# A decoder layer on eight cores: weight slabs laid out contiguously, a third norm sum and the last down product reordered, the first unit mixed anew

**Profiler page.** One profiled execution on the slowest core, in us unless ns is written; L12 is line 12 of the kernel. 1 busy time (PEld: TensorE's weight loads), 2 busy tenths in 40 slices (PEclk: granted clock), 3 DMA queues, 4 the chain that ended last, 5 costly groups with the idle time before them and its releaser, 6 DMA issues.

```text
span 2321.5 us, 40934 instructions; the slowest of 8 cores (2289.9 to 2321.5 us)
## 1 busy us (share of the span) xinstructions
PE 2213.3 (95%) x15452; PEld 1468.7 (63%) x15452; DVE 782.3 (34%) x1726; ACT 553.3 (24%) x1262; POOL 201.0 (9%) x190
## 2 busy tenths in 40 slices
PE   4999999999999999999999989999999999999995
PEld 3655656666666666666666656666666666666663
DVE  4734536465444433422223531131113111311145
ACT  3423233336445534211111211000010000001054
POOL 0000000000000010212210000110001000100010
PEclk9997899999999999999999989999999999999997
DMA  9655545575655556798898437576657766666565
GB/s 218 191 71 126 96 105 114 116 122 133 118 85 106 82 84 91 76 110 98 92 112 128 58 46 78 64 92 76 77 58 83 77 70 71 80 79 76 62 81 148
DMA packets 394256, 223.39 MB, mean 96 GB/s; under 512 B 140080, under 2 KB 389568, under 8 KB 391744
## 3 DMA queue, kind: packets, MB, share of 16 engines
q0 software_dynamic: 328624, 132.21, 52.2%
q1 hardware_dynamic: 65440, 88.56, 12.7%
HBM read 317.69 MB, written 35.26 MB: 152 GB/s over the span
## 4 chain that ended last, share of the span: by engine, by line
PE 92%; DVE 3%; DMA 2%; issue 1%; ACT 0%; DVEq 0%; POOL 0%; ACTq 0%; POOLq 0%; SPq 0%
PE ps L548 53%; PE ps L749 18%; PE ps L571 10%; PE ps L740 5%; DMA arena<-w_in 2%; PE ps L678 1%; PE ps L688 1%; DVE arena L1314 1%; PE ps L618 1%; PE ps L667 0%; PE ps L636 0%; PE ps L626 0%; PE ps L665 0%; DVE arena L1058 0%; PE ps L559 0%
## 5 line engine op out<-in xcount | busy, mean ns | idle before, releaser
L548 PE MATMUL ps<-arena 128*128 128x346 bf16 (+2 forms) x8144 | 1275.7, 317 | 6.5 <-DMA arena<-w_in 5.7
L548 PEld LDWEIGHTS ps<-arena 128*128 128x128 bf16 x8144 | 795.5, 98 | 440.8 <-issue 25.7
L749 PE MATMUL ps<-arena 128*128 128x346 bf16 (+4 forms) x2880 | 428.0, 312 | 5.9 <-DVE arena L1336 4.3
L749 PEld LDWEIGHTS ps<-arena 128*128 128x128 bf16 x2880 | 281.4, 98 | 153.5 <-issue 9.2
L571 PE MATMUL ps<-arena 128*128 128x256 bf16 (+1 forms) x2176 | 269.5, 280 | 2.1 <-DMA arena<-w_in 2.1
L1336 DVE TENSOR_TENSOR arena<-arena,ps 128x348 bf16<-128x348 f32 (+1 forms) x132 | 68.1, 516 | 546.6 <-PE ps L548 546.6
L1023 ACT ACTIVATE arena<-ps 128x348 f32<-128x348 f32 (+1 forms) x132 | 60.8, 461 | 790.7 <-PE ps L548 790.7
L571 PEld LDWEIGHTS ps<-arena 128*128 128x128 bf16 (+1 forms) x2176 | 209.4, 100 | 44.3 <-issue 15.8
L1296 DVE TENSOR_TENSOR arena<-arena,ps 128x346 f32<-128x346 f32 (+4 forms) x240 | 123.7, 516 | 265.0 <-PE ps L749 265.0
L740 PE MATMUL ps<-arena 128*128 128x346 bf16 (+1 forms) x768 | 118.9, 310 | 1.5 <-DVE arena L1153 1.5
L1288 DVE TENSOR_TENSOR arena<-ps,arena 128x346 f32<-128x346 f32 (+1 forms) x96 | 49.8, 519 | 204.3 <-PE ps L740 200.9
(11 more groups left out here) (112 smaller groups left out, 1300.7 us busy)
## 6 DMA issues: line engine op xcount, KB each, us to landing
arena<-w_in POOLq DMA_DIRECT2D x24, 1024.0 KB, 13.4
arena<-w_fd POOLq DMA_DIRECT2D x32, 704.0 KB, 9.3
arena<-w_in POOLq DMA_DIRECT2D x40, 512.0 KB, 11.6
arena<-w_fg POOLq DMA_DIRECT2D x20, 1024.0 KB, 12.7
arena<-w_fu POOLq DMA_DIRECT2D x20, 1024.0 KB, 16.4
arena<-sr SPq DMA_DIRECT2D x64, 256.0 KB, 2.9
rs<-arena SPq DMA_DIRECT2D x64, 256.0 KB, 3.2
arena<-xoT SPq DMA_DIRECT2D x16, 520.0 KB, 8.8
```

Source lines behind the costliest of these rows:

```text
L548: ins = pe.matmul(o, lhsT=wv[:, kt, c0:c0 + m], rhs=h[:, kt, :], start=kt == 0, stop=kt == KT - 1)
L749: ins = pe.matmul(o, lhsT=wv[:, kt, (nt % 2) * 128:(nt % 2) * 128 + 128], rhs=MT[:, kt, t0:t1], start=kt == 0, stop=kt == nk - 1)
```

**Timings so far.**

| what | value |
|---|---|
| time before | 2327.44 us median of 3 runs (2304.2 to 2331.01) |
| the profiled execution | 2323.02 us, span of its slowest core (core 3) 2321.5 us |
| TensorE busy in the span | 2213.3 us, 95% |
| VectorE, ScalarE, GpSimd busy | 782.3, 553.3, 201.0 us |
| core 3 / core 5: span, mean granted clock | 2321.5 us, 0.975 / 2289.9 us, 0.991 |
| core 3, 160 to 180 us: granted clock | 0.81 (core 5: 1.00) |
| core 3, 0 to 40 and 40 to 80 us: TensorE busy | 10.05 and 31.97 us |
| core 3, 2280 to 2322 us: TensorE busy, rate of the DMA | 13.81 us, 203 GB/s |
| last down product, groups of 448 columns: 176 products in 16 groups | 34.8 us |

**Reference program.**

```python
# per token: x -> mixer -> FFN -> final norm   (D_MODEL 2048, D_FF 5632)
h = rmsnorm(x, norm_mix)
qa, ka, va, gdown, ga, qb, kb, vb, gb, mg = split(h @ w_in)        # 11280 columns
o_a = gated_linear_attention(qa, ka, va, log_sigmoid(gdown @ w_gla_gate_up + b)/16)   # 4 heads
o_b = retention(rotary(qb), rotary(kb), vb)                                            # 4 heads
y_a = (rmsnorm_head(o_a) * silu(ga)) @ w_gla_up
y_b = (layernorm_head(o_b) * silu(gb)) @ w_ret_up
x = x + (sigmoid(mg[0]) * y_a + sigmoid(mg[1]) * y_b) @ w_out
h = rmsnorm(x, norm_ffn)
x = x + (silu(h @ w_ffn_gate) * (h @ w_ffn_up)) @ w_ffn_down
y = rmsnorm(x, norm_final)
# returned: y for 4 x 2048 prompt tokens and 128 sample tokens, and the new recurrent states
```

**Modification.** The host lays every weight slab out so that a partition's part is one contiguous row of up to 16 KB, and each slab is one transfer. In the second norm, the sum of the third block is formed after the first four FFN products (gate and up, two halves, block 0) instead of before them; ScalarE's rstd and VectorE's normalisation move with it. The last down product goes block by block over all 16 row tiles; its last four slabs go to a place of their own (LAST, over the FFN input that is no longer read), since each slab is now wanted by all three blocks, and the sums and stores of the final norm follow the new order. In the first unit the narrow gate products (GD) move to its end, and some halves of K and Q move beside earlier or later token tiles.

```diff
+REC = [(q, k) for k in range(8) for q in (("V", "K", "Q", "G") if UNITS[k][0] else ("V", "QK", "G"))]
...
     half = lambda q, b, d: (q, 0, b, d)
     beside = {3: [half("K", 2, 0)], 4: [half("K", 2, 1)], 5: [half("Q", 2, 0)], 6: [half("Q", 2, 1)], 7: [half("K", 3, 0)],
-              8: [half("K", 3, 1), ("GD", 2)], 9: [half("Q", 3, 0)], 10: [half("Q", 3, 1)], 11: [half("K", 4, 0)], 12: [half("K", 4, 1)],
-              13: [half("Q", 4, 0), ("GD", 3)], 14: [half("Q", 4, 1)], 15: [("GD", 4)], 16: [half("K", 0, 0)]}
+              8: [half("K", 3, 1)], 9: [half("Q", 3, 0)], 10: [half("Q", 3, 1)], 11: [half("K", 4, 0)], 12: [half("K", 4, 1)],
+              13: [half("K", 0, 0)], 14: [half("K", 0, 1)], 15: [half("Q", 4, 0)], 16: [half("Q", 4, 1)]}
     out = [("X", 0)]
     for i in range(17):
         out.append(("N", i))
...
         if i:
             out.append(("V", 0, i + 7 if i < 10 else i - 10))
         out += beside.get(i, [])
-    return out + [("V", 0, 7), half("K", 0, 1), half("K", 1, 0), half("K", 1, 1), ("GD", 0), ("GD", 1)]
+    return out + [("V", 0, 7), ("GD", 2), half("K", 1, 0), half("K", 1, 1), ("GD", 3), ("GD", 0), ("GD", 4), ("GD", 1)]
...
 def last_order():
 
-    return [(nt, b) for nt in range(8) for b in range(3)] + [(nt, b) for b in range(3) for nt in range(8, 16)]
+    return [(nt, b) for b in range(3) for nt in range(16)]
...
         group(("O", nt, b), eight, ("O", nt // 2))
         if nt == 13 and b:
             group(("R2", b - 1), eight)
-    group(("R2", 2), eight)
     for f in range(4):
         for j in range(6):
             slab(("FG", f, j), 1)
...
             for q, b in ffn_order(f, j):
                 group(("FG", f, j, q, b), eight, ("FG", f, j))
                 group(("FU", f, j, q, b), eight, ("FU", f, j))
+                if (f, j, q, b) == (0, 0, 1, 0):
+                    group(("R2", 2), eight)
         for cg in range(8):
-            slab(("FD", f, cg), 1)
+            if f < 3 or cg < 4:
+                slab(("FD", f, cg), 1)
         for nt, b in (last_order() if f == 3 else [(nt, b) for nt in range(16) for b in range(3)]):
             group(("FD", f, nt, b), eight, ("FD", f, nt // 2))
-            if f == 3 and nt == 9 and b:
+            if f == 3 and nt == 1 and b:
                 group(("RF", b - 1), eight)
     group(("RF", 2), eight)
     return gt, st
...
-    w_in = din("w_in", [D, IN_W]); w_gup = din("w_gup", [16, 512])
-    w_aup = din("w_aup", [1024, D]); w_bup = din("w_bup", [1024, D]); w_out = din("w_out", [D, D])
-    w_fg = din("w_fg", [D, DFF]); w_fu = din("w_fu", [D, DFF]); w_fd = din("w_fd", [DFF, D])
+    w_rec = din("w_rec", [28, 128, 4096]); w_gd = din("w_gd", [128, 256]); w_gup = din("w_gup", [16, 512])
+    w_ma = din("w_ma", [16, 128, 4096]); w_mu = din("w_mu", [16, 128, 2048]); w_out = din("w_out", [8, 128, 4096])
+    w_fg = din("w_fg", [4, 128, 22528]); w_fu = din("w_fu", [4, 128, 22528]); w_fd = din("w_fd", [4, 8, 128, 2816])
...
+    LAST = [Hv(O_HTO + i * 5632, 2816) for i in range(4)]
...
-            wv = slab(slab_key, nk * 256).rearrange("p (k n) -> p k n", k=nk)
+            if key[:2] == ("FD", 3) and nt >= 8:
+                w.wait_ge(last_in[nt // 2 - 4], 16)
+                wv = LAST[nt // 2 - 4].rearrange("p (k n) -> p k n", k=nk)
+            else:
+                wv = slab(slab_key, nk * 256).rearrange("p (k n) -> p k n", k=nk)
...
             columns(("O", nt, b), ("O", nt // 2), KT, nt, b)
             if nt == 13 and b:
                 column_sums(("R2", b - 1), b - 1, acc_at[b - 1])
-        column_sums(("R2", 2), 2, acc_at[2])
         for f in range(4):
             for j in range(6):
                 ncols = 256 if j < 5 else 128
...
                     w.wait_ge(h2_ready, 16 * (b + 1))
                     features(("FG", f, j, q, b), wg, q * 128, 128, HT[:, :, t0:t1])
                     features(("FU", f, j, q, b), wu, q * 128, 128, HT[:, :, t0:t1])
+                    if (f, j, q, b) == (0, 0, 1, 0):
+                        column_sums(("R2", 2), 2, acc_at[2])
             emptied_of(("FU", f, 5, 0, 2))
             for nt, b in (last_order() if f == 3 else [(nt, b) for nt in range(16) for b in range(3)]):
                 columns(("FD", f, nt, b), ("FD", f, nt // 2), 11, nt, b)
-                if f == 3 and nt == 9 and b:
-                    column_sums(("RF", b - 1), b - 1, 48 + 24 + 8 * b)
+                if f == 3 and nt == 1 and b:
+                    column_sums(("RF", b - 1), b - 1, 48 + 16 * b)
         column_sums(("RF", 2), 2, 96)
...
-        rstd(("R2", 2), 2)
         past = []
         for f in range(4):
             for j in range(6):
...
                         w.wait_ge(emptied[gt.bank[past[r - 2]]], gt.use[past[r - 2]] + 1)
                     past.append(ku)
                     act.activation(out=FT[r % 2][:, 0:t1 - t0], in_=o, func=AF.Silu).then_inc(emptied[gt.bank[key]], 1)
+                    if (f, j, q, b) == (0, 0, 1, 0):
+                        rstd(("R2", 2), 2)
         for nt, b in last_order():
             squares(("FD", 3, nt, b), nt, b)
             w.wait_ge(sq_ready, sq[0])
             xs = X1T[:, nt, FBL[b][0]:FBL[b][1]]
             act.activation(out=xs, in_=xs, func=AF.Copy, scale=CST[:, C_NFIN + nt:C_NFIN + nt + 1]).then_inc(xw_ready, 1)
-            if nt == 9 and b:
+            if nt == 1 and b:
                 w.wait_ge(h2_ready, 48)
                 rstd(("RF", b - 1), b - 1)
         rstd(("RF", 2), 2)
...
-        norm_columns(2, C_NFFN, HT, 3, h2_ready)
         r = 0
         for f in range(4):
             for j in range(6):
...
                     w.wait_ge(emptied[gt.bank[kg]], gt.use[kg] + 1)
                     dve.tensor_tensor(out=MT[:, j * 2 + q, t0:t1], in0=FT[r % 2][:, 0:n], in1=gemm(ku)[:, 0:n], op=ALU.mult).then_inc(emptied[gt.bank[ku]], 1)
                     r += 1
+                    if (f, j, q, b) == (0, 0, 1, 0):
+                        norm_columns(2, C_NFFN, HT, 3, h2_ready)
...
-            w.wait_ge(xw_ready, 24 + 8 * (b + 1))
+            w.wait_ge(xw_ready, 16 * (b + 1))
...
-            if b == 1 and nt >= 12:
-                final_norm(0, nt - 12)
-            elif b == 2 and nt in (12, 14):
-                final_norm(1, nt // 2 - 6)
+            if b == 1 and 4 <= nt < 8:
+                final_norm(0, nt - 4)
+            elif b == 2 and nt in (5, 8, 11, 14):
+                final_norm(1, nt // 3 - 1)
         add_squares(*order[47], FBL)
-        final_norm(1, 2)
-        final_norm(1, 3)
...
-            if name in ("GD", "Q", "K", "V", "G"):
-                br, h = UNITS[key[1]] if name != "GD" else (0, 0)
-                n = 16 if name == "GD" else 256
-                base = {"GD": GD, "Q": QB + h * 256, "K": KB + h * 256, "V": (VB if br else VA) + h * 256, "G": (GB if br else GA) + h * 256}[name]
-                v = RING[s][:, 0:KT * n].rearrange("p (k n) -> p k n", k=KT)
-                pool.dma_start(out=v, in_=cols(w_in, base, n, KT)).then_inc(ring_in[s], 16)
-            elif name == "QK":
-                h = UNITS[key[1]][1]
-                v = RING[s].rearrange("p (k n) -> p k n", k=KT)
-                pool.dma_start(out=v[:, :, 0:128], in_=cols(w_in, QA + h * 128, 128, KT)).then_inc(ring_in[s], 16)
-                pool.dma_start(out=v[:, :, 128:256], in_=cols(w_in, KA + h * 128, 128, KT)).then_inc(ring_in[s], 16)
+            if name == "GD":
+                pool.dma_start(out=RING[s][:, 0:256], in_=w_gd).then_inc(ring_in[s], 16)
             elif name == "MA":
-                v = RING[s].rearrange("p (k n) -> p k n", k=KT)
-                pool.dma_start(out=v[:, :, 0:128], in_=cols(w_in, MG + key[1] * 128, 128, KT)).then_inc(ring_in[s], 16)
-                pool.dma_start(out=v[:, :, 128:256], in_=cols(w_in, MG + D + key[1] * 128, 128, KT)).then_inc(ring_in[s], 16)
+                pool.dma_start(out=RING[s], in_=w_ma[key[1]]).then_inc(ring_in[s], 16)
             elif name == "MU":
-                v = RING[s][:, 0:2048].rearrange("p (k n) -> p k n", k=8)
-                pool.dma_start(out=v[:, :, 0:128], in_=cols(w_aup, key[1] * 128, 128, 8)).then_inc(ring_in[s], 16)
-                pool.dma_start(out=v[:, :, 128:256], in_=cols(w_bup, key[1] * 128, 128, 8)).then_inc(ring_in[s], 16)
+                pool.dma_start(out=RING[s][:, 0:2048], in_=w_mu[key[1]]).then_inc(ring_in[s], 16)
             elif name == "O":
-                v = RING[s].rearrange("p (k n) -> p k n", k=KT)
-                pool.dma_start(out=v, in_=cols(w_out, key[1] * 256, 256, KT)).then_inc(ring_in[s], 16)
+                pool.dma_start(out=RING[s], in_=w_out[key[1]]).then_inc(ring_in[s], 16)
             elif name in ("FG", "FU"):
-                n = 256 if key[2] < 5 else 128
-                v = RING[s][:, 0:KT * n].rearrange("p (k n) -> p k n", k=KT)
-                pool.dma_start(out=v, in_=cols(w_fg if name == "FG" else w_fu, key[1] * 1408 + key[2] * 256, n, KT)).then_inc(ring_in[s], 16)
```

(53 more changed lines are left out.)

**Outcome.** Change in run time: -0.94%.

The kernel with the change took 2302.74 us (median of 15 runs, 2285.19 to 2312.08) against 2326.42 us for the kernel before, timed beside it: a ratio of 0.9906 with a 95% interval of 0.9876 to 0.9935, about 22 us.

What follows compares the result with a forecast made beforehand. TensorE, busy for 95% of the span, was taken as the bound, with gains only where it idles or its clock is low. 6 + 3 + 9 + 11 = 29 us off 2327 gave 2298; predicted 2297 us, between 2266 and 2317.

Steps and rivals of the forecast that it cites:

- Second norm: At the second norm's ones products: the third sum, now behind four FFN products, is hidden by them; 9 us gained.
- End: Last down product: blocks 0 and 1 leave under the next block's products and two sums stop waiting; 11 us gained.
- Start: Head of the first unit: contiguous rows lessen a slab's engine time, shared with the token tiles; 6 us gained.
- bytes read as the limit: Case for the weight slabs: if bytes read limit, engine time falls only about a fifth (218 against 300 GB/s).
- Small weight waits: TensorE's small waits for weights, placed after the start of the kernel: 3 us gained.
- The way it might have been slower: Last down product, block 0: six slabs at one per 9.3 us stall TensorE some 30 us, ending at 2328 us.

**Why the prediction was right in sum and wrong at the start.**

The forecast was 2297 us, 29 to 30 us under the time before, from four terms; the kernel took 2302.7 us, about 22 us less by the ratio. Two terms were right to a microsecond or so, in part by luck, and two came to nothing.

**The main cause** is the order of TensorE's work around the two norms; nearly all of the gain depends on it. On the mean of eight cores the stretch from the second norm's first sum to the last down product fell by 10.1 us, and the stretch from there to the end by 11.6 us. With the third sum of the second norm alone put back ahead of the FFN, the first stretch was 891.2 us again, as before the change (891.5). With the old order of the last down product alone put back, the second stretch was 109.5 us again (109.4 before). The contiguous weights alone gave a ratio of 1.000 (0.997 to 1.003), the new order of the first unit alone 1.0015 (0.9986 to 1.0045). With all the new orders and the weights in their natural shape, 9.9 of the 10.1 us and 7.9 of the 11.6 were there; the other 3.7 us need both the order and the layout.

**Second norm: 9 us forecast, 10.1 measured.** The step was that four FFN products hide the wait of 8.6 us for the last block's squares. They do: TensorE reaches the ones product with nothing to wait for, and only 1.4 us of a wait for the normalised block remain, 7.2 us less. The other 2.9 us were not in the sum; the row that goes with them is the clock, granted at 0.84 in the 10 us behind the long wait (59 matmuls, with that sum alone put back) and at 1.00 at that place after the change (68 matmuls). By the rows that is about 2 us, an estimate; it was read from the windows, not isolated by a run. So the term came out near 9 because a wait that was not seen (1.4 us) was outweighed by a gain of the clock that was not seen either.

**End: 11 us forecast, 11.6 measured.** The step was that two blocks leave under the next block's products and that two sums stop waiting. The stores are right: the last ones land in 4.0 us instead of 11.2, and 4.4 us are gone behind TensorE's last down product. One of the two sums stopped waiting (5.3 us to 0.3), since VectorE no longer normalises block 0 right ahead of it. That the other would stop too is a step that failed: its wait grew (4.1 us to 6.0), as VectorE now makes four normalisations of block 1 among the last block's squares, and not two. TensorE's own part fell by 7.2 us, 2.2 more than that one wait; most of these go with the clock, granted at 0.82 behind the old order's long wait and at 1.00 at that place after the change, where 212-column products take 0.092 us instead of 0.110 (about 2 us by the rows, an estimate). So the term is right in size by luck: one wait that did not go was made up for by a clock that was not in the sum.

**Start: 6 us forecast, 0.6 measured.** The failed step is that a slab's lighter transfer would give its engine time to the token tiles. The engines' time did come free: in the first 75 us the weight queue took 26.7% of the sixteen engines instead of 41.4%. But the same 3.23 MB of weights and 11.8 MB of the rest arrived in it, and TensorE waited 33.5 us of the first 60 instead of 32.2. With the contiguous weights alone the first unit ended 2.3 us earlier, and the new order of the first unit alone ended it 1.6 us later. With half of the bytes of the first three slabs left out, at the same number of packets, it ended 10.2 us earlier (one run), and the token tile at the head of the chain, issued at 2.4 us before any slab had landed, took 6.5 us less to land. So the start is limited by the bytes that have to arrive, not by the packets that carry them; a part of the 10.2 us may run through the fourth token tile, which the program releases only when the second slab has landed. The forecast allowed for bytes read as the limit only by a smaller relief, about a fifth of a slab's engine time (its own 218 against 300 GB/s make it over a quarter). The relief was larger than that, from 52.2% to 32.0% of the engines' time over the whole kernel, and it still brought no gain at the start. The weights are read as float32, so 3.23 MB written are 6.5 MB read, and with the other 11.8 MB that is 18.3 MB in 75 us, 244 GB/s per core with eight cores loading at once. The Trainium skill (page "HBM Reference", section "Specifications (TRN2)") gives a core about 358 GB/s when both cores of a pair stream. The rate here, a mean that takes in the pauses between transfers, stays under that, though single slices of 1.9 us in it reach 406 GB/s of bytes written (core 2 after the change); no run here shows which part of the path is the limit.

**Small weight waits: 3 us forecast, none measured.** The forecast put these waits after the start. On core 3 TensorE had only two, of 5.7 and 2.1 us, and both lie in the first 62 us, so the term counted the start a second time. They did go (7.2 us on the mean of the eight cores), but the waits for token tiles grew from 30.2 to 38.1 us. A wait that is replaced by the next one in the queue is not a gain.

**The way it might have been slower**, a stall of about 30 us when six slabs are wanted in a row, was real but small. With the natural layout under the new order TensorE did wait for those slabs, and the last down product took up to 87.5 us instead of 79.4, depending on the core; the mean loss of the stretch to the end was 3.7 us. It was overestimated because the landing time of a transfer (9.3 us) was taken as the time between two of them, while several are under way together: on the worst core the slabs took 24.5 us to land in the median, and yet the waits for them came to 5.4 us. With the contiguous layout the stall is gone. Beside the 2.3 us in the first unit, that is the one place where the layout pays.

**What to carry to other kernels.**

When TensorE is busy for 95% of the span, look for the places where it waits for a reduction that closes a block, and put products of the next stage before the product that needs it: here one such move gave 10.1 us of 2326. Closing the blocks of the last product one by one, so that normalisations and stores leave under later products, gave 11.6 us, of which 3.7 need the contiguous layout; the layout alone moved the time of the kernel by nothing that can be measured. Look also at the clock behind a wait: here, by an estimate from the rows, it added some 2 us to each of the two gains. Before counting on a lighter transfer, ask whether the bytes or the packets fill the time: if the bytes per microsecond stay the same when the engines' share falls, the wait only passes to the next transfer. A layout that is worth nothing alone can still be what allows an order with a tighter deadline.

**What was not expected of the hardware.**

The granted clock of 0.81 comes to pairs of cores (0 and 1, 2 and 3, and so on) together: in the profiled run after, cores 0 to 3 have a mean of 0.979 to 0.980 and cores 4 to 7 one of 0.991 to 0.995. It starts at about 155 us, when the first unit has ended and TensorE works without gaps, though the cores that stay at 1.00 do the same work. It is at 0.81 in the window from 165 to 310 us, and back at 1.00 from 320 us on (core 2):

```profile
165.00:310.00 145.00, 142.79 (x907) 89.44 (x906) 62.50 (x149) 43.12 (x96) 2.64 (x5) 0.81 0.49 110
...
165.00:310.00 145.00, 136.70 (x1033) 92.44 (x1032) 66.55 (x159) 49.66 (x110) 2.65 (x5) 0.98 0.52 127
```

These are cores 2 and 5 of the same execution after the change: 907 matmuls against 1033 in the same 145 us. In the granted clock's two levels, 1.2 and 2.4 GHz, 1.00 is the upper one, and 0.81 lies between them. On one chip at least eleven of thirteen runs of the kernel before had such a pair, on another one of nine that were compared. With the layout alone it came in nine of ten runs on the first chip. The first unit's order alone was run only on the second, where it is rare; the whole change had it in eleven of fifteen runs, but with the new orders under the old layout none of four runs on the first chip had it. So whether an order of work changes how often it comes is open, and what sets it off was not found; it moves the median of a kernel by about as much as this whole change did.
